# Who issues the loads of three tables: one queue for V, another for gates and activations

## The chip, the cores and the metric

One core of a Trainium2 chip runs the whole program. The metric is the device time of one execution in microseconds, as the median over runs. The core has a tensor engine (PE), a vector engine (DVE), an activation engine (ACT), a general one (POOL) and a sync engine (SP). SP, ACT and POOL issue transfers here, each into a queue of its own; sixteen DMA engines work these queues off. In the profile q1 is SP's queue, q10 is ACT's and q0 is POOL's.

## The reference

The reference is one inference step of a small backbone of two layers, over 128 context tokens and 512 latent tokens of width 1024, in float32. Each layer mixes tokens (a gated convolution with a recurrent scan in the first, attention in the second) and then runs a channel mixer called PEER, which is the part that matters here. For each token, 8 heads pick 16 of 16384 experts each, with a gate value per pick; an expert is a row of table U and a row of table V:

```python
s1, i1 = lax.top_k(s[:, :, 0], PEER_TOPK)
s2, i2 = lax.top_k(s[:, :, 1], PEER_TOPK)
...
sc, pos = lax.top_k(cand, PEER_TOPK)
eidx = jnp.take_along_axis(cidx, pos, axis=-1)
gate = jax.nn.softmax(sc, axis=-1).astype(h.dtype)
...
a = jax.nn.gelu(jnp.einsum('td,tkd->tk', xi, u_tab[ei]), approximate=False)
return jnp.einsum('tk,tkd->td', gi * a, v_tab[ei])
```

U and V are 64 MB each in a layer (16384 rows of 1024 float32).

## The kernel before

`peer` (line 1156) is called once for each layer. It splits the 640 tokens in two ways. The first 256 tokens (`GATHERED = 2` tiles of 128) are done by gathering: POOL fetches the picked rows of U and V with indirect DMAs, 128 rows of 4 KB at a time, 256 such picks of U and 256 of V in a layer. DVE multiplies a U row with the token and sums (`meet`, line 1610), ACT applies GELU to eight of these dots at once (`activate`, line 1486), DVE multiplies with the gates (`weights`, line 1615) and adds the V rows by their weights (`add_row`, line 1628). Six U rows and six V rows are held at a time; a slot's next gather is issued when its row is used.

The other 384 tokens are done densely, in two parts of 128 steps (`STEPS = 128`; a step is one tile of 128 experts).

In the first part PE multiplies all of U with the tokens, one tile of 128 experts a step (`dots_of`, line 1370). ACT applies GELU (`gelu`, line 1446) and stores the tile, 128 experts by 384 tokens, to the DRAM table `act_rows` (`store_acts`, line 1451). Beside this the gate values of the picked experts are spread out into a dense table, experts by tokens, and stored by ACT to the DRAM table `gate_rows` (`gates_out`, line 1480).

In the second part, for each tile `k` of 128 experts, DVE multiplies the tile's activations with its gates (`weigh`, line 1635, semaphore `weighed`), and PE multiplies the result with the tile's V rows into six PSUM banks (line 1417; six products a tile, two records each in the profile), and counts `tile_done`. Everything that this reads comes from DRAM in blocks:

- V, 2 tiles a block, 1024 KB, into four slots (`v_in`, line 1300). 64 blocks.
- activations, 4 tiles a block, 768 KB, into two buffers (`w_in`, line 1293): even blocks into the arena, odd blocks into `mod_scale`. 32 blocks. Rows of 1536 bytes. A buffer is free again when PE has done the tiles that were in it.
- gates, 8 tiles a block, 1536 KB, into two buffers (`g_in`, line 1283). 16 blocks. The layout makes this 24 runs of 512 bytes for each of 128 partitions. A buffer is free when DVE has weighed its tiles.

All three are issued by SP, in one loop over V's blocks `n`. Before V's block `n`, a gate block is issued if `n % 4 == 0` and an activation block if `n % 2 == 0`; so the order in SP's queue is gates, activations, V, V, activations, V, V, and again. SP waits in this order too: gates wait for `weighed`, activations for `tile_done`, V for `tile_done` of the tiles that were in its slot, four blocks earlier. The first gate block also waits until all gates of the first part are stored; V's block 2 waits until PE has left the first part (`dots_full`), since its slot lies where U was.

DVE and ACT go through one list of steps `i` that goes on from the first part: at step `i`, DVE does `weigh(i - 126)`, then `weights`, then 6/5 of a `meet` and 6/5 of an `add_row` on average (`pace`, line 1127: `116 + 6 * (i - STEPS + 1) // 5` picks by step `i`). ACT at step `i` does the `activate` that belongs to the picks of step `i - 1`, and in the second part nothing else. Both engines work strictly in the order of their lists.

Of the kernel before, what the change touches and what calls it, by code (L numbers as in the profile page):

```python
# [1100 lines left out]
STEPS = 4 * STAGE  # L1101
# [54 lines left out]
def peer(nc, s, m, a, l):  # L1156
# [88 lines left out]
    with phase(nc, f"q_full q_out s_full s_out keys_full keys_out w_landed*2 late_landed*2 u_landed*{U_SLOTS} u_ready dots_full "  # L1245
# [3 lines left out]
        @block.sync  # L1249
        def _(sp):  # L1250
            def load_u(i):
                for q in range(4):
                    sp.dma_start(u_raw[32 * q:32 * q + 32, i % U_SLOTS], u_dense[i, q])\
                        .then_inc(S.u_landed[i % U_SLOTS], 16)

            def load_w(dst, n, sem):
                for q in range(4):
                    sp.dma_start(dst[32 * q:32 * q + 32], quarter(a.peer_w_q[l], n, q)).then_inc(sem, 16)

            for n in range(2):  # L1260
                load_w(late_slots[n], n, S.late_landed[n])
            for n in range(2, LOADS):
                sp.wait_ge(S.q_full, 4 * (n - 1))
                load_w(slots[n % 2], n, S.w_landed[n % 2])
            for n in range(2, LOADS):
                sp.wait_ge(S.q_full, CHUNKS + 4 * (n - 1))
                load_w(late_slots[n % 2], n, S.late_landed[n % 2])
            sp.wait_ge(S.q_full, CHUNKS + 12)
            for i in range(U_SLOTS):
                load_u(i)  # L1270
            for i in range(U_SLOTS, TILES):
                sp.wait_ge(S.u_ready, i - U_SLOTS + 1)
                load_u(i)

            for n in range(TILES // VBLOCK):
                if n % 4 == 0:
                    g = n // 4
                    if g == 0:
                        for b in range(2):
                            sp.wait_ge(S.gates_stored[b], 16 * TG // 2)  # L1280
                    if g >= 2:
                        sp.wait_ge(S.weighed, GBLOCK * (g - 1))
                    sp.dma_start(g_in[:, g % 2].rearrange("p g i t -> p g (i t)"),
                                 m.gate_rows[0:TG, :, g * GBLOCK:(g + 1) * GBLOCK, :].rearrange("g j i t -> j g (i t)"))\
                        .then_inc(S.g_landed[g % 2], 16)
                if n % 2 == 0:
                    w = n // 2
                    if w >= 2:
                        sp.wait_ge(S.tile_done, ABLOCK * (w - 1))
                    for b in range(ACT_SLOTS):  # L1290
                        upto = TILES if w >= 2 else ABLOCK * (w + 1)
                        sp.wait_ge(S.act_stored[b], 16 * (upto // ACT_SLOTS))
                    sp.dma_start(w_in[w % 2],
                                 m.act_rows[w * ABLOCK:(w + 1) * ABLOCK, :, 0:ND].rearrange("k j t -> j k t"))\
                        .then_inc(S.w_in_landed[w % 2], 16)
                if n == 2:
                    sp.wait_ge(S.dots_full, TILES)
                if n >= V_SLOTS:
                    sp.wait_ge(S.tile_done, VBLOCK * (n - V_SLOTS + 1))
                sp.dma_start(v_in[n % V_SLOTS], v_dense[n]).then_inc(S.v_landed[n % V_SLOTS], 16)  # L1300
# [121 lines left out]
        @block.scalar  # L1422
        def _(act):
            def query_out(c, late):
                at = c + CHUNKS * late
                act.wait_ge(S.q_full, at + 1)
                if at >= 2:
                    act.wait_ge(S.s_full, at - 1)
                n = ND if late else N0
                nc.scalar.activation(q_cur[:, c % 2, 0:n], m.ps[:, c % 2, 0:n], ACT.Copy).then_inc(S.q_out, 1)  # L1430

            def scores_out(c, late):
                act.wait_ge(S.s_full, c + CHUNKS * late + 1)
                t0, t1 = (GATHERED, T) if late else (0, GATHERED)
                src = m.ps[:, 2 + c % 2, 0:(t1 - t0) * P].rearrange("p (t n) -> p t n", n=P)
                nc.scalar.activation(scores[:, t0:t1, c // 2, c % 2], src, ACT.Copy).then_inc(S.s_out, 1)

            def softmax(t):
                act.wait_ge(S.soft_ready, t + 1)
                nc.scalar.activation(gate, gate, ACT.Exp).then_inc(S.exp_ready, 1)  # L1440

            def gelu(i):
                act.wait_ge(S.dots_full, i + 1)
                if i >= ACT_SLOTS:
                    act.wait_ge(S.act_stored[i % ACT_SLOTS], 16 * (i // ACT_SLOTS))
                nc.scalar.activation(act_out[:, i % ACT_SLOTS], m.ps[:, i % 4, 0:ND], ACT.Gelu)\  # L1446
                    .then_inc(S.gelu_done, 1)

            def store_acts(i):
                act.wait_ge(S.gelu_done, i + 1)  # L1450
                act.dma_start(m.act_rows[i, :, 0:ND], act_out[:, i % ACT_SLOTS])\
                    .then_inc(S.act_stored[i % ACT_SLOTS], 16)

            def choice_out(t):
                act.wait_ge(S.choice_full, t + 1)
                if t >= 1:
                    act.wait_ge(S.hot_ready, GROUPS * t)
                nc.scalar.activation(chosen, m.ps[:, 4, 0:3 * P].rearrange("p (s t) -> p s t", s=3), ACT.Copy)\
                    .then_inc(S.choice_out, 1)

            def apply_gate(n):
                act.wait_ge(S.hot_ready, n + 1)
                for tok in range(HOT):
                    one, at = hot_i[:, n % 2, tok], n % GROUPS * HOT + tok
                    e = nc.scalar.activation(one, one, ACT.Copy, scale=chosen[:, 2, at:at + 1])  # L1465
                e.then_inc(S.gated, 1)

            def gates_out(n):
                g = n // 2
                for half in range(2):  # L1470
                    act.wait_ge(S.gates_full, 2 * n + half + 1)
                    if n % 2 == 0 and half == 0 and g >= 2:
                        act.wait_ge(S.gates_stored[g % 2], 16 * (g // 2))
                    at = n % 2 * HOT + half * 4
                    nc.scalar.activation(gates[:, g % 2, :, at:at + 4].rearrange("p i t -> p t i"),  # L1475
                                         m.ps[:, 6 + half, :].rearrange("p (t i) -> p t i", t=4), ACT.Copy)\
                        .then_inc(S.gates_out, 1)
                if n % 2 == 1:
                    act.wait_ge(S.gates_out, 2 * n + 2)
                    act.dma_start(m.gate_rows[g], gates[:, g % 2]).then_inc(S.gates_stored[g % 2], 16)  # L1480

            def activate(half):
                act.wait_ge(S.dotted, 8 * half + 8)
                if half >= 2:
                    act.wait_ge(S.weight_ready, half - 1)
                nc.scalar.activation(active[:, half % 2], dots[:, half % 2], ACT.Gelu).then_inc(S.gelu_ready, 1)  # L1486

            for g in range(4):
                act.wait_ge(S.keys_full, g + 1)
                nc.scalar.activation(keysT[:, 4 * g:4 * g + 4], m.ps[:, 4 + g, :].rearrange("p (c n) -> p c n", n=P),  # L1490
                                     ACT.Copy).then_inc(S.keys_out, 1)
            for at in range(2 * CHUNKS):
                query_out(at % CHUNKS, at // CHUNKS)
                if at >= 1:
                    scores_out((at - 1) % CHUNKS, (at - 1) // CHUNKS)
                if at == CHUNKS + 4:
                    softmax(0)
            scores_out(CHUNKS - 1, 1)
            softmax(1)
            for i in range(LAST):  # L1500
                if i < STEPS:
                    for n in groups_at(i - 3):
                        gates_out(n)
                    gelu(i)
                    store_acts(i)
                    if decode_at(i) is not None and decode_at(i)[1] == 0:
                        softmax(GATHERED + decode_at(i)[0])
                    if decode_at(i - 3) is not None and decode_at(i - 3)[1] == 2:
                        choice_out(decode_at(i - 3)[0])
                    for n in groups_at(i - 1):  # L1510
                        apply_gate(n)
                for half in halves_by(i - 1):
                    activate(half)

# [689 lines left out]
```

## Time and profile before

| | us |
|---|---|
| median of 3 runs | 4857.65 |
| lowest and highest | 4847.53, 4859.39 |
| the profiled execution | 4848.87 |
| its span, first to last instruction | 4847.0 |
| PE busy in the span | 4338.9 (90%) |
| DVE busy | 3063.9 (63%) |
| POOL busy | 1396.0 (29%) |
| ACT busy | 920.8 (19%) |

The profile is of one execution. The span is shorter than the execution's time by 1.9 us, which lie around it. PE's share of 90% is an average over the whole program. The second part of the mixer lies at 1819 to 2543 us in the first layer and at 4096 to 4816 us in the second. A row of a timeline gives the start, the duration, the engine, the line, the tensors and how many instructions are merged; in brackets stands how long the engine was idle before it and what ended that. "PEclk" is the clock that was granted to PE, 1.00 being 2.4 GHz and 0.50 being 1.2 GHz. The DMA share is the mean busy share of the sixteen DMA engines; packets overlap, so that it can be over 1.

### The profile page before, as it was taken

Reading aid. Unit: us, or ns where it says so; the run is one execution under the profiler, and the core shown is the slowest. Engines: PE = TensorE matmul, PEld = TensorE weight load, DVE = VectorE, ACT = ScalarE, POOL = GpSimd, SP = SyncE. Lnnn points to the kernel's source line nnn. Section 1 sums busy time; section 2 is a strip of 40 time slices with the busy share of each in tenths; the row PEclk is TensorE's granted clock in tenths of the full one; section 3 lists DMA queues with packets and bytes.
Section 4 is the critical chain, followed back from the end, with each engine's and each line's share of the span. In section 5 each row is a group of like instructions: output and inputs, shape, how many; then the busy total and the mean of one; then the engine's idle time right before and its main releaser. Section 6 shows DMA issues by size and latency. Waiting matters only on the chain. (4 is left out here: it accounts for less than half of the span.)

```text
span 4847.0 us, 44244 instructions
## 1 busy us (share of the span) xinstructions
PE 4338.9 (90%) x14942; PEld 2440.8 (50%) x14942; DVE 3063.9 (63%) x5509; ACT 920.8 (19%) x1966; POOL 1396.0 (29%) x1300
## 2 busy tenths in 40 slices
PE   7997668988999998999997799798899999999997
PEld 2545564745566563444443444564466655444443
DVE  2004673789989876566552444488898987566565
ACT  1002221111334450000001143110143543000000
POOL 0001630124111244454430332022311134454452
PEclk9999878999999999999998889899999999999998
DMA  4117014679888899999972400658988999999996
GB/s 165 70 35 214 12 40 99 149 210 322 229 236 245 267 353 390 382 392 383 391 293 83 130 1 18 143 144 244 288 245 227 257 284 368 389 386 391 384 391 225
DMA packets 639152, 1147.92 MB, mean 237 GB/s; under 512 B 53540, under 2 KB 425380, under 8 KB 632648
## 3 DMA queue, kind: packets, MB, share of 16 engines
q1 hardware_dynamic: 445040, 507.40, 34.9%
q0 software_dynamic: 148032, 537.01, 31.5%
q10 hardware_dynamic: 45856, 100.69, 5.7%
q8 instruction: 120, 1.97, 0.2%
q14 instruction: 104, 0.85, 0.1%
HBM read 1040.78 MB, written 104.14 MB: 236 GB/s over the span
## 5 line engine op out<-in xcount | busy, mean ns | idle before, releaser
L1370 PE MATMUL ps<-hT,arena 128*128 128x384 f32 x4096 | 1377.8, 495 | 121.1 <-DVE arena L1601 120.6
L1370 PEld LDWEIGHTS ps<-hT,arena 128*128 128x128 f32 x4096 | 780.0, 193 | 666.3 <-DVE arena L1601 115.5
L1310 POOL DMA_INDIRECT arena<-in_peer_v,small x512 | 548.4, 1071 | 1444.8 <-DVE mod_shift L1628 1354.0
L1306 POOL DMA_INDIRECT arena<-in_peer_u,small x512 | 592.0, 1156 | 796.2 <-DVE tail L1610 454.3
L1417 PE MATMUL ps<-arena 128*128 128x512 f32 x1536 | 695.3, 614 | 92.2 <-DMA arena<-in_peer_v 92.2
L1417 PE MATMUL ps<-arena,mod_scale 128*128 128x512 f32 x1536 | 664.4, 592 | 0.0
L1628 DVE SCALAR_TENSOR_TENSOR mod_shift<-arena,tail,mod_shift 128x1024 f32<-128x1024 f32 x508 | 651.8, 1283 | 12.1 <-DVE h L1573 1.0
L1610 DVE CUSTOM_DVE_ANT_0 arena<-arena,h 128x1024 f32<-128x1024 f32 x512 | 617.3, 1215 | 15.5 <-DMA arena<-in_peer_u,small 12.6
L1417 PEld LDWEIGHTS ps<-arena 128*128 128x128 f32 x1536 | 301.0, 198 | 484.8 <-issue 482.9
L1417 PEld LDWEIGHTS ps<-arena,mod_scale 128*128 128x128 f32 x1536 | 291.8, 190 | 367.4 <-issue 366.9
L1601 DVE STREAM_TRANSPOSE arena<-arena 128x1024 f32<-128x1024 f32 x256 | 317.7, 1241 | 166.5 <-PE ps L1370 124.3
L1635 DVE TENSOR_TENSOR arena<-arena 128x384 f32<-128x384 f32 x128 | 71.2, 557 | 540.4 <-DMA arena<-act_rows 540.4
L1446 ACT ACTIVATE arena<-ps 128x384 f32<-128x384 f32 x256 | 125.4, 490 | 978.2 <-PE ps L1370 978.2
L1349 PE MATMUL ps<-hT,arena 128*128 128x256 f32 (+1 forms) x1024 | 291.4, 439 | 10.0 <-DMA arena<-in_peer_w_q 10.0
L1486 ACT ACTIVATE tail<-tail 128x8 f32<-128x8 f32 x64 | 13.3, 207 | 1341.0 <-DVE tail L1610 1336.5
L1465 ACT ACTIVATE arena<-arena,h 128x128 f32<-128x128 f32 x768 | 234.9, 388 | 38.8 <-ACT arena L1446 38.8
L1349 PEld LDWEIGHTS ps<-hT,arena 128*128 128x128 f32 x1024 | 193.7, 194 | 82.9 <-DMA arena<-in_peer_w_q 10.4
L542 PE MATMUL ps<-hT,arena 128*128 128x512 f32 x384 | 198.5, 599 | 2.2 <-PEq L70 2.2
L1387 PEld LDWEIGHTS ps<-arena,mod_scale 128*128 128x128 f32 x1536 | 186.6, 192 | 25.4
L1475 ACT ACTIVATE arena<-ps 128x512 f32<-128x512 f32 x192 | 185.7, 1064 | 16.8 <-PE ps L1387 16.8
L1387 PE MATMUL ps<-arena,mod_scale 128*128 128x128 f32 x1536 | 187.0, 275 | 0.0
L251 PE MATMUL ps<-hT,silu_c 128*2 128x128 f32 x1152 | 138.3, 281 | 42.8 <-DMA hT<-in_w_mod 42.2
(270 smaller groups left out, 3929.6 us busy)
## 6 DMA issues: line engine op xcount, KB each, us to landing
arena<-in_peer_u SPq DMA_DIRECT2D x1024, 128.0 KB, 5.5
arena<-in_peer_v SPq DMA_DIRECT2D x128, 1024.0 KB, 12.3
act_rows<-arena ACTq DMA_DIRECT2D x256, 192.0 KB, 5.2
gate_rows<-arena ACTq DMA_DIRECT2D x48, 1024.0 KB, 7.7
arena<-gate_rows SPq DMA_DIRECT2D x32, 1536.0 KB, 40.6
hT<-in_w_mod SPq DMA_DIRECT2D x144, 256.0 KB, 3.7
arena<-in_peer_w_q SPq DMA_DIRECT2D x64, 512.0 KB, 14.9
arena<-act_rows SPq DMA_DIRECT2D x32, 768.0 KB, 20.3
```

The lines of the kernel that those rows point to most:

```text
L542: pe.matmul(m.ps[:, b, :], lhsT, m.hT[:, k, 0:512], start=first, stop=end)
L1306: pool.indirect_dma_start(u_rows[:, p % U_ROWS], None, u_table, at).then_inc(m.u_landed[p % U_ROWS], 16)
L1310: pool.indirect_dma_start(v_rows[:, p % V_ROWS], None, v_table, at).then_inc(m.v_landed[p % V_ROWS], 16)
L1349: mm = pe.matmul(m.ps[:, c % 2, 0:end - first], w[:, k, c % 4 * P:(c % 4 + 1) * P], m.hT[:, k, first:end], start=(k == 0), stop=(k == KD - 1))
L1370: mm = pe.matmul(m.ps[:, i % 4, 0:ND], u_turned[:, i % 2, k], m.hT[:, k, N0:N], start=(k == 0), stop=(k == KD - 1))
L1387: mm = pe.matmul(m.ps[:, 6 + half, c * P:(c + 1) * P], hot_j[:, n % 2, tok], hot_i[:, n % 2, tok], start=True, stop=True)
L1417: mm = pe.matmul(m.ps[:, o, :], w_in[k // ABLOCK % 2][:, k % ABLOCK, t * P:(t + 1) * P], v_in[v % V_SLOTS][:, k % VBLOCK, half * 512:(half ...
L1465: e = nc.scalar.activation(one, one, ACT.Copy, scale=chosen[:, 2, at:at + 1])
L1475: nc.scalar.activation(gates[:, g % 2, :, at:at + 4].rearrange("p i t -> p t i"), m.ps[:, 6 + half, :].rearrange("p (t i) -> p t i", t=4), ...
L1601: dve.transpose(u_turned[:, i % 2].rearrange("p c (m a) -> p m c a", m=4), u_raw[:, i % U_SLOTS].rearrange("p m (c b) -> p m c b", b=32)). ...
L1610: dve.tensor_tensor_reduce(row, row, m.h[:, p // P], 1.0, 0.0, ALU.mult, ALU.add, dots[:, half % 2, j:j + 1]).then_inc(S.dotted, 1)
L1628: dve.scalar_tensor_tensor(y, row, by, y, ALU.mult, ALU.add).then_inc(S.dve_added, 1)
```

## The change

The loads of gates and of activations move from SP's loop to ACT. ACT gets two functions, `load_gates` and `load_acts`, with the same waits and the same transfers as before, on semaphores of the same names. It calls them in its list of steps, behind the last GELU and store of the first part (step 127, `done == 0`): gates 0, activations 0, gates 1, activations 1. After that, at `done`, a multiple of 8, it issues the gate block `done // 8 + 1`, and at `done`, a multiple of 4, the activation block `done // 4 + 1`, ahead of the `activate` of that step. SP's loop keeps V alone; the wait for the stored gates stays in front of its first block, since that block's slot lies where the gates were built.

```diff
@@ the second part in SP's program @@
             for n in range(TILES // VBLOCK):
-                if n % 4 == 0:
-                    g = n // 4
-                    if g == 0:
-                        for b in range(2):
-                            sp.wait_ge(S.gates_stored[b], 16 * TG // 2)
-                    if g >= 2:
-                        sp.wait_ge(S.weighed, GBLOCK * (g - 1))
-                    sp.dma_start(g_in[:, g % 2].rearrange("p g i t -> p g (i t)"),
-                                 m.gate_rows[0:TG, :, g * GBLOCK:(g + 1) * GBLOCK, :].rearrange("g j i t -> j g (i t)"))\
-                        .then_inc(S.g_landed[g % 2], 16)
-                if n % 2 == 0:
-                    w = n // 2
-                    if w >= 2:
-                        sp.wait_ge(S.tile_done, ABLOCK * (w - 1))
-                    for b in range(ACT_SLOTS):
-                        upto = TILES if w >= 2 else ABLOCK * (w + 1)
-                        sp.wait_ge(S.act_stored[b], 16 * (upto // ACT_SLOTS))
-                    sp.dma_start(w_in[w % 2],
-                                 m.act_rows[w * ABLOCK:(w + 1) * ABLOCK, :, 0:ND].rearrange("k j t -> j k t"))\
-                        .then_inc(S.w_in_landed[w % 2], 16)
+                if n == 0:
+                    for b in range(2):
+                        sp.wait_ge(S.gates_stored[b], 16 * TG // 2)
                 if n == 2:
                     sp.wait_ge(S.dots_full, TILES)
                 if n >= V_SLOTS:
                     sp.wait_ge(S.tile_done, VBLOCK * (n - V_SLOTS + 1))
                 sp.dma_start(v_in[n % V_SLOTS], v_dense[n]).then_inc(S.v_landed[n % V_SLOTS], 16)
@@ ACT's program @@
+            def load_gates(g):
...
+                if g >= 2:
+                    act.wait_ge(S.weighed, GBLOCK * (g - 1))
+                act.dma_start(g_in[:, g % 2].rearrange("p g i t -> p g (i t)"),
...
+            def load_acts(w):
+                if w >= 2:
+                    act.wait_ge(S.tile_done, ABLOCK * (w - 1))
...
+                act.dma_start(w_in[w % 2],
...
@@ ACT's list of steps @@
                     for n in groups_at(i - 1):
                         apply_gate(n)
+                done = i - STEPS + 1
+                if done == 0:
+                    for g in range(2):
+                        load_gates(g)
+                        load_acts(g)
+                if done > 0 and done % GBLOCK == 0 and done // GBLOCK + 1 < TILES // GBLOCK:
+                    load_gates(done // GBLOCK + 1)
+                if done > 0 and done % ABLOCK == 0 and done // ABLOCK + 1 < TILES // ABLOCK:
+                    load_acts(done // ABLOCK + 1)
                 for half in halves_by(i - 1):
                     activate(half)
```

## Rows read from the trace of the kernel before

**Rows 1.** The page's slices, 40 of 121 us each.

```profile
DMA  4117014679888899999972400658988999999996
GB/s 165 70 35 214 12 40 99 149 210 322 229 236 245 267 353 390 382 392 383 391 293 83 130 1 18 143 144 244 288 245 227 257 284 368 389 386 391 384 391 225
```

**Rows 2.** Waits: engine, line, what for: us in total, times, longest.

```profile
DVE arena L1635 <- DMA arena<-act_rows: 540.4, 32, 19.5
...
PE ps L1417 <- DMA arena<-in_peer_v: 92.2, 24, 12.3
...
DVE mod_scale L1635 <- DMA mod_scale<-act_rows: 15.1, 2, 7.7
```

**Rows 3.** Stretches: length; busy PE, PEld, DVE, ACT, POOL; PEclk, DMA share, GB/s.

```profile
1877.40:1920.30 42.90, 41.45 (x97) 18.17 (x97) 25.23 (x37) 0.21 (x1) 20.36 (x18) 1.00 1.04 390
...
1965.90:2010.10 44.20, 44.17 (x97) 19.44 (x98) 27.16 (x40) 0.42 (x2) 21.44 (x19) 0.93 1.02 384
2010.10:2056.00 45.90, 41.35 (x97) 18.05 (x96) 25.47 (x38) 0.21 (x1) 23.29 (x20) 0.97 1.01 376
2056.00:2102.50 46.50, 43.66 (x96) 18.98 (x96) 27.90 (x40) 0.21 (x1) 23.54 (x20) 0.95 1.04 392
...
2460.70:2501.90 41.20, 41.20 (x98) 18.24 (x97) 28.51 (x41) 0.21 (x1) 19.11 (x16) 1.00 1.00 364
```

**Rows 4.** DMA queues, 1848 to 1864 us: packets, MB, busy share.

```profile
q0 software_dynamic: 1500, 5.46, 88.0%
q1 hardware_dynamic: 1499, 0.77, 16.1%
```

**Rows 5.** DMA queues, 1828 to 1832 us.

```profile
q1 hardware_dynamic: 428, 1.64, 102.7%
```

**Rows 6.** Timeline of SP.

```profile
1804.48 17.03 SPq L1293 DMA_DIRECT2D arena<-act_rows  x1
...
1827.27 2.45 SPq L1283 DMA_DIRECT2D arena<-gate_rows  x1
1853.97 8.86 SPq L1293 DMA_DIRECT2D arena<-act_rows  x1
```

**Rows 7.** Timeline of DVE, first layer.

```profile
1828.35 0.56 DVE L1635 TENSOR_TENSOR arena<-arena 128x384 f32<-128x384 f32 x1 [14.86 <-DMA arena<-act_rows]
...
1842.27 0.58 DVE L1635 TENSOR_TENSOR mod_scale<-mod_scale,arena 128x384 f32<-128x384 f32 x1
...
1845.11 0.58 DVE L1635 TENSOR_TENSOR mod_scale<-mod_scale,arena 128x384 f32<-128x384 f32 x1
...
1874.72 0.56 DVE L1635 TENSOR_TENSOR arena<-arena 128x384 f32<-128x384 f32 x1 [17.78 <-DMA arena<-act_rows]
```

**Rows 8.** Timeline of PE, first layer, and its first tiles of the second.

```profile
1831.02 22.92 PE L1417 MATMUL ps<-arena 128*128 128x512 f32 x48 [12.33 <-DMA arena<-in_peer_v]
...
1877.39 20.84 PE L1417 MATMUL ps<-arena 128*128 128x512 f32 x48 [2.86 <-DMA arena<-in_peer_v]
...
1965.93 23.73 PE L1417 MATMUL ps<-arena 128*128 128x512 f32 x48 [4.21 <-DMA arena<-in_peer_v]
1989.49 20.76 PE L1417 MATMUL ps<-arena,mod_scale 128*128 128x512 f32 x48
...
4106.04 23.75 PE L1417 MATMUL ps<-arena 128*128 128x512 f32 x48 [10.58 <-DMA arena<-in_peer_v]
```

**Rows 9.** Line 1283 (issue ns, first and last start); landing of issues.

```profile
L1283 SPq DMA_DIRECT2D arena<-gate_rows x32: 392/791/2472, 1804.0 to 4735.4; - x32
...
arena<-in_peer_v SPq DMA_DIRECT2D x128, 1024.0 KB, 12.3
...
arena<-gate_rows SPq DMA_DIRECT2D x32, 1536.0 KB, 40.6
```

**Rows 10.** Timeline of ACT at the parts' border; its stores (line 1451).

```profile
1819.24 0.33 ACTq L1451 DMA_DIRECT2D act_rows<-arena  x1
...
L1451 ACTq DMA_DIRECT2D act_rows<-arena x256: 325/326/372, 1018.9 to 4096.0; - x128
```

More of the change, by code:

```diff
@@ L1480, in gates_out @@
                     act.dma_start(m.gate_rows[g], gates[:, g % 2]).then_inc(S.gates_stored[g % 2], 16)
+            def load_gates(g):
+                if g == 0:
+                    for b in range(2):
+                        act.wait_ge(S.gates_stored[b], 16 * TG // 2)
+                if g >= 2:
+                    act.wait_ge(S.weighed, GBLOCK * (g - 1))
+                act.dma_start(g_in[:, g % 2].rearrange("p g i t -> p g (i t)"),
+                              m.gate_rows[0:TG, :, g * GBLOCK:(g + 1) * GBLOCK, :].rearrange("g j i t -> j g (i t)"))\
+                    .then_inc(S.g_landed[g % 2], 16)
+            def load_acts(w):
+                if w >= 2:
+                    act.wait_ge(S.tile_done, ABLOCK * (w - 1))
+                for b in range(ACT_SLOTS):
+                    upto = TILES if w >= 2 else ABLOCK * (w + 1)
+                    act.wait_ge(S.act_stored[b], 16 * (upto // ACT_SLOTS))
+                act.dma_start(w_in[w % 2],
+                              m.act_rows[w * ABLOCK:(w + 1) * ABLOCK, :, 0:ND].rearrange("k j t -> j k t"))\
+                    .then_inc(S.w_in_landed[w % 2], 16)
             def activate(half):
```

## The prediction

> **What bounds the kernel now.** I read the slices of the page first, then the waits, then the two second parts of the mixer (one per layer) in stretches of eight tiles, then single instructions and queues. The slices show two long plateaus, six slices of 121 us at the end of each layer, in which the DMA engines are busy at 9 tenths or more and move 382 to 393 GB/s [rows 1]. These are the stretches that the change touches; nothing else of the kernel is changed. The waits name two parties there: PE stands 92.2 us in all for V, and DVE stands 540.4 us for the activation table in its arena buffer, against 15.1 us for the one in mod_scale [rows 2]. It is tempting to read the first as the price that the change gives back. Whether it can be given back depends on what the DMA engines do meanwhile, so the stretches decide.
>
> Cut at the starts of PE's blocks of eight tiles, the first layer's stretches have a DMA share of 1.04 at 390 or 391 GB/s, and last 42.9 to 46.5 us. Five of the thirteen lie below that: the pair at 1965.90 and 2010.10 with 1.02 and 1.01, another such pair (44.0 and 46.4 us long) and one of 1.03 at the end [rows 3]. The share goes over 1 because packets overlap; the highest that it holds is 1.04, and I take that as full. All thirteen, from 1877.4 to 2460.7, take 583.3 us, 44.9 us each. PE alone needs 41.2 us for eight tiles: that is the last stretch of [rows 3], in which it never waits. So for thirteen of sixteen blocks the transfers are the slower party, by some 3 us, and PE's wait for V is how that shows. A wait at a full queue is not a wait that another queue removes.
>
> What eight tiles ask of the DMA engines, from single windows. Beside gate loads, gathers take 88.0% of 16 us for 5.46 MB and gates 16.1% for 0.77 MB, with 1500 packets of one queue to 1499 of the other [rows 4]. A gather is 512 KB (0.524 MB): 5.46 MB cost 14.1 us, so one costs 1.35 us. A gate load is 1536 KB (1.57 MB): 0.77 MB cost 2.58 us, so one costs 5.3 us. V alone moves 1.64 MB in 4 us at 102.7% [rows 5]: 1024 KB cost 2.6 us, four of them 10.5, and two activation loads of 768 KB by the same price 3.9. Gathers by the code are 6/5 of a row in a step, twice: 19.2 in eight tiles, 25.9 us. The sum is 45.6 us of share, over 1.04 that is 43.9 us. The mean of 44.9 has about 1 us of slack in it, and that is all that a different order of the same bytes can win.
>
> **The change part by part.** The bytes, their number of packets, PE's and DVE's instructions are the same. What changes is order and issuer.
>
> *V leaves the shared queue.* Now the order is: activations odd, V, V, gates, activations even, V, V. SP hands over the gates at 1827.27, the even activations (for the arena buffer) at 1853.97, and hangs there 8.86 us before the next V [rows 6]; DVE gets the activations at 1874.72 after 17.78 us of idling [rows 7], PE its V at 1877.39 after 2.86 us [rows 8]. Gates take 40.6 us to land at the median [rows 9]: they alternate with gathers packet for packet, and all behind them waits. After the change V is issued as soon as PE frees a slot, up to eight tiles ahead, and should land before PE asks. PE's 92.2 us for V go to nearly nothing. What is late next is the activation load, still behind the gates in its own queue: DVE weighs late, and PE waits for `weighed` instead. Price of the exchange per stretch: 43.9 us of transfers remain against 41.2 us of PE, so a stall of about 3 us stays. Bounds: 0 us won if the share is already full, 92.2 us less the two waits at the parts' starts (12.33 and 10.58 us [rows 8]), 69.3 us, if it were not. I take the row nearest to it, the DMA share, and hence only the idle that it shows: the five stretches below 1.04 lose 44.2 x 0.02/1.04 + 45.9 x 0.03/1.04 + 44.0 x 0.02/1.04 + 46.4 x 0.03/1.04 + 44.1 x 0.01/1.04 = 0.85 + 1.32 + 0.85 + 1.34 + 0.42 = 4.8 us a layer. That idle comes from PE being late with freed tiles after a stall at a halved clock (granted mean 0.93 in the stretch before it); with V and gates further ahead the queues have work then. I count half of it as won: -2.4 us a layer.
>
> The Trainium skill speaks against the change: "DMA: Bandwidth & Descriptors", section "Issuing engines are not separate DMA queues", says that transfers started by several engines run on the same DMA engines, and that spreading them saves only the sequencers' issue time. By it the sum would be 0 instead of -2.4 us a layer. The share of 1.04 agrees.
>
> *The first loads start later.* SP issued the first gates at 1804.0 [rows 9] and the activations at 1804.48 [rows 6], while PE was still in the first part. ACT comes to its new block only behind the last GELU and its store, at 1819.24 + 0.33 = 1819.6 [rows 10]. V's first two loads take the earlier place. Landing of the first activations was 1828.35 [rows 7]. The work in front of them grows by four V loads, 10.5/1.04 = 10.1 us, at most: 1838.4. At least it is 0 later. PE began at 1831.0 [rows 8], after the change at 1831 to 1839. I take 8 us later. Yet the DMA engines were busy all that time with V that had to come anyway, so PE begins late with V already there, and loses its 3 us stalls until it is where it was: the queue's total sets the end, the late start costs 0. If that cover fails it costs 8 us a layer.
>
> *The second gates and activations.* ACT issues them at once behind the first, and the activations for tiles 4 to 7 now stand behind 1536 KB of gates, which they did not. DVE's four steps from the first landing last until 1842.27, 13.9 us [rows 7]; gates at 5.3 us alone to 32.8 us beside gathers (3072 packets of 512 B at 1499 per 16 us [rows 4]), then 2 us of activations, make them land 7 to 35 us after the first. PE has 20.8 us of work from the first four tiles [rows 8]. Cost 0 to 14 us; DVE, once stalled, stops the gathers, and gates then run at their own 5.3 us, so I take the low end: 0.
>
> *Waits on ACT.* ACT now waits for freed tiles and holds while its queue is full, as SP did for 8.86 us [rows 6]. Behind it stand the GELUs of the gathers' dots, one for eight rows, and behind each of them DVE's `weights`. By the pace (6/5 rows a step, eight to a GELU) one falls into the two steps in which DVE could still go on at steps 24, 64 and 104 only, three times a layer; DVE's step is 2.84 us [rows 7]. Cost 0 to 3 x 2 x 2.8 = 17 us a layer; gates drain meanwhile, so I take 0. Issues on ACT itself are 64 of 0.33 us [rows 10] on an engine with nothing else to do there. SP's and POOL's other work is not moved.
>
> *Sum.* Two layers: -2 x 2.4 = -5 us. Profiled execution 4848.87 us, after 4844 us. The median of the runs shown is 4857.65, 8.8 us above the profiled one, so the forecast is 4852 us.
>
> **The rivals.** *PE is set free* (4788 us): the stalls were head-of-line blocking and nothing else, and 69.3 us go: 4857.65 - 69.3. For it: the landing of 40.6 us, PE's wait named V. Against it: eight tiles would have to pass in 41.2 us, 16.75 MB (390 GB/s x 42.9 us) at 407 GB/s with the gates in it, where only V alone shows 409 [rows 5]. Between it and the forecast stands a milder case: all 4.8 us of idle come back, and the steadier stalls spare PE the halved clock, some 3 us in three stretches (23.73 against 20.76 us [rows 8]): -2 x (4.8 + 9) = -28, 4830 us.
>
> *The activations come late* (slower). In the new queue gates compete with two others. One packet in turn each, 3072 gate packets beside gathers and V need 32.8 us plus the V that comes in that time, 10.1 us: 43 us, and 45 with the activations behind them. It decides from the point where this passes the 41.2 us of PE and the DMA engines run dry of gathers, because DVE stands: then every stretch pays 45 + 1.2 (weighing and start) - 44.9 = about 1.3 us and the gathers' restart, 1 to 2 us more: 3 x 15 x 2 = 90 us, 4948 us; paid only at the start it is the 8 us twice, 4874 us. The Trainium skill, same page, section "Queues, rings and completion order", states that each DMA engine goes round its queues packet by packet; were both other queues never empty, gates would get one turn in three. The 1500 to 1499 packets agree for two queues; for three no row here shows it. Against a large loss: while gates are in the way the share is 1.04, and a DVE that stands makes them faster.
>
> *The change does not take V out of the way*: SP's issue could be held up by ACT's full queue. Then V lands late as now, 4857 us. Against: ACT's stores were issued in 325 to 372 ns each, also while SP hung for 17.03 us at 1804.48 [rows 6, 10].
>
> **How the numbers follow.** Forecast, within 15 us of before (with V held up too): 0.55. Milder gain 0.18, PE set free 0.07. Late start not made up 0.12, late activations all through 0.08. 0.3% of 4857.65 is 14.6 us, about what a measurement of this kernel can tell from no change. Faster 0.25, same 0.55, slower 0.20. The likeliest case alone spans 4843 to 4867. The range for 8 in 10 leaves out the two far ends: 4820 to 4886.
>
> **What would show it.** Right: PE's wait for V near 0, its stalls put down to DVE's weighing (line 1635 now); DVE's wait moved from arena to mod_scale activations (15.1 us now); V landing in under its 12.3 us [rows 9]; DMA share in the stretches still 1.04, their length 43 to 46 us; PE's first tile 5 to 10 us later. Wrong: stretches of 41.2 us (PE is free), a share clearly under 1.03 in the stretches (order cost transfers), or bytes per second above 395.

## The result and the profile after

The changed kernel takes 5038.68 us at the median, the kernel before 4857.62 us: a ratio of 1.0376 (95% interval 1.0347 to 1.0405). It is 181 us slower. I had forecast 4852 us and a range of 4820 to 4886, so the prediction was wrong. The profiled execution took 5025.62 us, 176.8 us over that of before.

The page's slices after, as [rows 1]: the plateaus of the second parts are longer and lower (at most 365 GB/s in a slice, where it was up to 392).

```profile
DMA  4117016589888999899972400659988899999995
GB/s 159 67 42 206 4 38 138 147 253 285 245 235 243 321 361 338 325 344 343 345 263 80 126 1 17 138 167 291 263 260 224 236 346 365 342 345 342 346 340 206
```

The waits after, as [rows 2] (line 1647 is the weighing, line 1400 the product with V):

```profile
DVE mod_scale L1647 <- DMA mod_scale<-act_rows: 631.0, 30, 26.6
...
PE ps L1400 <- DVE mod_scale L1647: 199.7, 28, 14.2
...
DVE arena L1647 <- DMA arena<-act_rows: 68.0, 4, 25.9
...
PE ps L1400 <- DVE arena L1647: 40.4, 2, 20.3
```

PE's wait for V is gone, all 92.2 us of it. In its place PE waits 240.1 us for weighed tiles, and DVE's wait has moved from the arena's activations, which are now first behind nothing, to the odd ones in mod_scale, which now stand behind gates. So far it is what the prediction said would take the wait's place, and among its signs of being right: PE's wait for V near 0, V landing in 10.2 us instead of 12.3, DVE's wait moved to mod_scale. The sign that failed is the next one, the DMA share.

The stretch from the first block of four tiles to the start of the last, first and second layer (columns as in [rows 3]). The kernel before:

```profile
1831.00:2522.50 691.50, 656.02 (x1489) 287.59 (x1490) 416.46 (x586) 3.76 (x18) 330.81 (x289) 0.97 1.03 384
4106.00:4795.60 689.60, 655.72 (x1489) 287.43 (x1490) 416.12 (x586) 3.76 (x18) 330.78 (x289) 0.97 1.03 384
```

The kernel after:

```profile
1840.50:2615.60 775.10, 668.71 (x1489) 292.29 (x1490) 415.86 (x586) 3.76 (x18) 335.38 (x289) 0.93 0.92 338
4205.60:4972.40 766.80, 673.47 (x1489) 293.86 (x1490) 416.60 (x586) 3.76 (x18) 335.20 (x289) 0.93 0.93 341
```

This is the view on which the account rests. Length times DMA share is 712 us before and 713 us after in the first layer: the same transfers take the same engine time. After the change the DMA engines are about a tenth less busy, and the stretch is as much longer. The two stretches are longer by 83.6 and 77.2 us, and PE stands 20.33 and 20.0 us before its first tile, against 12.33 and 10.58 [rows 8]: 160.8 + 17.4 = 178 us, against 176.8 us between the two profiled executions.

Where the idle time lies, by one stretch of eight tiles, from the landing of one odd activation block to the next, 1912 to 1966 (53.6 us, one of the longer ones; the mean is 775.1 / 15.5 = 50.0 us, before 691.5 / 15.5 = 44.6):

```profile
1912.00:1918.00 6.00, 5.43 (x7) 2.31 (x8) 5.87 (x10) 0.00 (x0) 2.57 (x2) 0.50 0.10 24
1918.00:1924.00 6.00, 6.00 (x15) 2.67 (x14) 6.00 (x9) 0.00 (x0) 4.78 (x5) 0.95 0.87 300
1924.00:1930.00 6.00, 6.00 (x15) 2.67 (x14) 6.00 (x9) 0.00 (x0) 4.78 (x5) 1.00 0.98 312
1930.00:1960.00 30.00, 26.99 (x63) 11.61 (x61) 8.73 (x12) 0.21 (x1) 10.60 (x11) 0.99 1.04 397
1960.00:1966.00 6.00, 0.00 (x0) 0.00 (x0) 0.40 (x1) 0.00 (x0) 0.00 (x0) 0.50 0.93 355
```

And what the engines do there (timeline of DVE, POOL and ACT):

```profile
1911.96 0.56 DVE L1647 TENSOR_TENSOR mod_scale<-mod_scale,arena 128x384 f32<-128x384 f32 x1 [21.99 <-DMA mod_scale<-act_rows]
...
1915.13 1.96 POOL L1293 DMA_INDIRECT arena<-in_peer_v,small  x1 [22.71 <-DVE mod_shift L1640]
...
1922.54 0.37 ACTq L1471 DMA_DIRECT2D arena<-gate_rows  x1
1936.43 2.50 ACTq L1481 DMA_DIRECT2D mod_scale<-act_rows  x1
...
1965.60 0.56 DVE L1647 TENSOR_TENSOR mod_scale<-mod_scale,arena 128x384 f32<-128x384 f32 x1 [25.28 <-DMA mod_scale<-act_rows]
```

When the odd activations land at 1911.96, they are nearly the last thing in any queue. Only the end of the even activations behind them is still to come (63 packets of ACT's queue from 1912 to 1918); V's queue moves nothing in these 6 us. The gathers that were in flight came in while DVE stood for 21.99 us, and POOL may issue no more until DVE has used rows. So the DMA engines are nearly empty (share 0.10 for 6 us) until the gather of 1915.13 and its followers arrive, and are below full until about 1930, when the gates issued at 1922.54 run. These had to wait for four weighed tiles, 10.6 us after the landing. The next odd activations, behind those gates, reach DVE 43.1 us after the gates were issued.

In the kernel before, V stood behind the same gates. When the activations landed at 1874.72 [rows 7], V was still to come and covered DVE's restart: in the 4 us from 1872 to 1876, SP's queue alone fills the engines (packets, MB, share), and they stay full for the next 23 us (columns as in [rows 3]):

```profile
q1 hardware_dynamic: 520, 1.63, 104.8%
...
1875.00:1898.00 23.00, 20.61 (x48) 9.23 (x49) 22.87 (x34) 0.21 (x1) 15.23 (x13) 1.00 1.04 397
```

### The profile page after: what moved, and what is told of

Read it like the earlier page. It is cut to its first block and busy times, and to the rows that moved or that the text cites. A ratio compares the mean times of both kernels' runs of the same rounds, so it can differ in the third digit from the quotient of the medians.

```text
span 5023.8 us, 44246 instructions
## 1 busy us (share of the span) xinstructions
PE 4364.4 (87%) x14942; PEld 2453.4 (49%) x14942; DVE 3065.1 (61%) x5509; ACT 920.8 (18%) x1966; POOL 1404.4 (28%) x1300
## 5 line engine op out<-in xcount | busy, mean ns | idle before, releaser
L1400 PE MATMUL ps<-arena,mod_scale 128*128 128x512 f32 x1536 | 721.5, 633 | 199.7 <-DVE mod_scale L1647 199.7
L1400 PE MATMUL ps<-arena 128*128 128x512 f32 x1536 | 667.7, 595 | 40.4 <-DVE arena L1647 40.4
L1640 DVE SCALAR_TENSOR_TENSOR mod_shift<-arena,tail,mod_shift 128x1024 f32<-128x1024 f32 x508 | 651.7, 1283 | 12.1 <-DVE h L1585 1.0
L1400 PEld LDWEIGHTS ps<-arena,mod_scale 128*128 128x128 f32 x1536 | 310.5, 204 | 610.1 <-issue 383.9
L1647 DVE TENSOR_TENSOR mod_scale<-mod_scale,arena 128x384 f32<-128x384 f32 x128 | 71.3, 557 | 631.0 <-DMA mod_scale<-act_rows 631.0
L1370 PEld LDWEIGHTS ps<-arena,mod_scale 128*128 128x128 f32 x1536 | 186.7, 192 | 25.3
## 6 DMA issues: line engine op xcount, KB each, us to landing
arena<-in_peer_v SPq DMA_DIRECT2D x128, 1024.0 KB, 10.2
arena<-gate_rows ACTq DMA_DIRECT2D x32, 1536.0 KB, 35.1
```

Source lines behind the costliest of these rows:

```text
L1370: mm = pe.matmul(m.ps[:, 6 + half, c * P:(c + 1) * P], hot_j[:, n % 2, tok], hot_i[:, n % 2, tok], start=True, stop=True)
L1400: mm = pe.matmul(m.ps[:, o, :], w_in[k // ABLOCK % 2][:, k % ABLOCK, t * P:(t + 1) * P], v_in[v % V_SLOTS][:, k % VBLOCK, half * 512:(half ...
L1640: dve.scalar_tensor_tensor(y, row, by, y, ALU.mult, ALU.add).then_inc(S.dve_added, 1)
```

## The experiments

Three theories at first. ORDER: the odd activations stand behind gates, and that costs. THREE QUEUES: V in a queue of its own takes turns from the gates. ISSUER: ACT's waits and long issues hold up what is behind them. Later came CYCLE (each us by which the gates wait for weighed tiles lengthens every stretch) and GAP (the loss is the time in which the DMA engines have nothing to do when DVE restarts). All times below are medians; ratios are to the kernel before on the same chip. "Loop" is the two stretches from PE's first block of four tiles to the start of its last, added.

| run | us | ratio (95% interval) | loop, us | DMA share in it |
|---|---|---|---|---|
| before (profiled execution) | 4857.6 | | 1381.1 | 1.03, 1.03 |
| changed | 5038.7 | 1.0376 (1.0347 to 1.0405) | 1541.9 | 0.92, 0.93 |
| e1 activations before gates | 4902.8 | 1.0119 (1.0103 to 1.0135) | 1413.1 | 1.01, 1.01 |
| e2 gates alone on ACT | 4859.8 | 1.0027 (1.0016 to 1.0038) | 1372.8 | 1.02, 1.02 |
| e3 activations alone on ACT | 4851.8 | 1.0004 (0.9993 to 1.0014) | 1369.4 | 1.03, 1.03 |
| e4 first blocks by SP | 5039.0 | 1.0396 (1.0381 to 1.0411) | 1573.6 | 0.92, 0.93 |
| e5 gates alone, first by SP | 4847.5 | 0.9986 (0.9977 to 0.9996) | 1364.9 | 1.03, 1.03 |
| e6 three gate buffers | 4902.4 | 1.0097 (1.0082 to 1.0112) | 1419.0 | 1.00, 1.01 |
| e7 e1, loads two steps later | 4967.1 | 1.0237 (1.0222 to 1.0252) | 1462.7 | 0.98, 0.97 |
| e8 gates two tiles later | 5035.7 | 1.0382 (1.0365 to 1.0399) | 1544.9 | 0.94, 0.94 |
| e9 three V blocks held | 4916.0 | 1.0125 (1.0103 to 1.0147) | 1430.2 | 0.99, 0.99 |
| e10 two V blocks held | 4934.5 | 1.0160 (1.0135 to 1.0185) | 1443.7 | 0.99, 0.98 |

**e1**, the order in ACT's queue turned round (at the start too: gates 0, activations 0, activations 1, gates 1):

```diff
-                if done > 0 and done % GBLOCK == 0 and done // GBLOCK + 1 < TILES // GBLOCK:
-                    load_gates(done // GBLOCK + 1)
                 if done > 0 and done % ABLOCK == 0 and done // ABLOCK + 1 < TILES // ABLOCK:
                     load_acts(done // ABLOCK + 1)
+                if done > 0 and done % GBLOCK == 0 and done // GBLOCK + 1 < TILES // GBLOCK:
+                    load_gates(done // GBLOCK + 1)
```

> The changed kernel, but ACT issues the activation block ahead of the gate block wherever both fall on one step (and at the start gates 0, activations 0, activations 1, gates 1). V stays alone on SP's queue. Theory ORDER (the odd activations land 42 us after the gates in front of them were issued; DVE stands 25 us of every eight tiles for them, gathers dry up and the DMA engines go idle): DVE's 631 us for the mod_scale activations fall under 100 us, the DMA share in the stretches of eight tiles goes back from 0.92 to 1.02 or more, and the time falls by 140 to 190 us to 4850 to 4900 us; the even activations now stand behind gates, as in the kernel before. Theory THREE QUEUES (V in a queue of its own takes turns from gates, whatever the order): gates still land late, time stays within 40 us of 5039. Theory ISSUER (ACT's waits and full queue hold up the work behind them): time stays within 40 us of 5039, since ACT waits as often.

4902.8 us: 136 of the 181 us are back, by two blocks changing places. ORDER's own figures are narrowly missed (107.3 us of waiting for mod_scale instead of under 100, share 1.01 instead of 1.02, 4903 instead of at most 4900). DVE's wait for mod_scale falls from 631.0 us, that for the arena's activations rises to 475.3. DVE still stands for activations behind gates nearly as long as in the kernel before (540.4), so standing there is not the cost by itself. What may be different is what follows: behind the even activations the next gates need no tile of the block that has just landed. This run does not show that by itself. THREE QUEUES and ISSUER, which forecast no change, fall as main causes.

**e2** and **e3**, one table on ACT, the other back on SP, in the old order:

```diff
@@ e2, ACT at done == 0, and no load_acts later; SP issues activations, V, V @@
                     for g in range(2):
                         load_gates(g)
-                        load_acts(g)
@@ e3, ACT at done == 0, and no load_gates later; SP issues gates, V, V, V, V @@
                     for g in range(2):
-                        load_gates(g)
                         load_acts(g)
```

> The changed kernel, but the activation blocks go back to SP's queue with V, in the old order (activations, V, V); ACT issues the gates alone. Three queues are busy, but nothing stands behind gates. Theory ORDER: DVE's waits for activations fall from 700 us to under 150, PE's waits in the second parts (240 us now) to under 60; the DMA engines are full again and set the pace of about 44 us for eight tiles: 4815 to 4860 us, the fastest of the four. Theory THREE QUEUES: gates beside two other queues land later than their next use, 43 us or more, DVE stands for gates: over 4950 us. Theory ISSUER: half of ACT's issues are gone, so about half of the 181 us: 4930 to 4970 us.

> The changed kernel, but the gate blocks go back to SP's queue with V, in the old order (gates, V, V, V, V); ACT issues the activations alone. Theory ORDER: activations stand behind nothing, DVE's waits for them fall to under 150 us; V stands behind gates as in the kernel before, and PE waits for V some 50 to 100 us: 4830 to 4880 us. Theory THREE QUEUES: the same three queues are busy as in the changed kernel, but gates and V share one: it says about the time before, 4858 us, too. Theory ISSUER: ACT's waits for freed tiles and its issues are still there, only the gates are gone: 4930 us or more.

Both are at the time of before, within 0.3%. In both DVE now stands for gates (370.7 and 423.5 us): another table is last, and the time is nearly the same; the DMA share is 1.02 and 1.03. ORDER's range holds in both, but e2 is not the fastest, as it said, and PE's waits there are 109.5 us, not under 60. THREE QUEUES had the same time for e3, so e3 does not tell the two apart; e2 does, with over 4950 us forecast. The gates alone on a queue do come late, as THREE QUEUES says (landing, the median in the last column):

```profile
arena<-gate_rows ACTq DMA_DIRECT2D x32, 1536.0 KB, 58.0
```

58.0 us against 40.6 [rows 9]; but nothing stands behind them. ISSUER predicted 4930 us and more in both, and falls again.

**e4**, the late start by itself:

```diff
+                if n in (0, 2, 4):
+                    if n != 2:
+                        g = n // 4
+                        sp.dma_start(g_in[:, g % 2].rearrange("p g i t -> p g (i t)"),
...
+                    if n < 4:
+                        w = n // 2
...
+                        sp.dma_start(w_in[w % 2],
...
-                if done == 0:
-                    for g in range(2):
-                        load_gates(g)
-                        load_acts(g)
```

> The changed kernel, but the first two gate and the first two activation blocks are issued by SP at the old places among V's first blocks; all later ones by ACT as changed. Measures the late start by itself (PE's first tile came 20.3 us after the first part's end, 12.3 us before the change). Theory that the start is 8 us a layer and the loop is not bound by the DMA engines any more, so that it is paid in full: 10 to 20 us faster than the changed kernel, 5019 to 5029. Rival, as the prediction had it, that a late start is made up: within 5 us of 5039. If the start were the main loss, 4900 or less.

PE's first tile came 8 us earlier in the first layer and 6 in the second, and the median did not move: 5039.0. In the profiled execution, which is 14 us above the median, the loop is longer instead, by 32 us; why is not shown. The theory that the start is paid in full misses, the rival holds. The later start is not where the loss is.

**e5**, e2 with the first gate block issued by SP at its old place:

```diff
+                    sp.dma_start(g_in[:, 0].rearrange("p g i t -> p g (i t)"),
+                                 m.gate_rows[0:TG, :, 0:GBLOCK, :].rearrange("g j i t -> j g (i t)"))\
+                        .then_inc(S.g_landed[0], 16)
...
-                    for g in range(2):
-                        load_gates(g)
+                    load_gates(1)
```

> The run with the gates alone on ACT, but the first gate block is issued by SP at its old place ahead of V's first block; ACT issues the second and all later ones. Theory: in that run the stretches are bound by the DMA engines (share 1.04) and only its start was 10 us a layer later (22.4 against 12.3 us of PE standing), so an early first block gives back 10 to 20 us of its 4860: 4838 to 4852 us, slightly under the kernel before. Rival, a late start is made up in a part that the DMA engines bound: within 5 us of 4860.

A ratio of 0.9986 against e2's 1.0027, some 20 us. PE stands 7 and 5 us less at the starts (22.44 to 15.4, 21.6 to 16.9 us), and the loop is 8 us shorter: here, where the DMA engines are full, an earlier start is not eaten up by the loop, as it was in e4. This version is under the kernel before by 0.1%, with an interval that excludes 1 (0.9977 to 0.9996).

**e6**, a third gate buffer, so that gates go out four tiles earlier, still ahead of the odd activations:

```diff
-                if g >= 2:
-                    act.wait_ge(S.weighed, GBLOCK * (g - 1))
+                if g >= 3:
+                    act.wait_ge(S.weighed, GBLOCK * (g - 2))
...
-                if done > 0 and done % GBLOCK == 0 and done // GBLOCK + 1 < TILES // GBLOCK:
-                    load_gates(done // GBLOCK + 1)
...
+                if done > 0 and done % GBLOCK == ABLOCK and done // GBLOCK + 2 < TILES // GBLOCK:
+                    load_gates(done // GBLOCK + 2)
```

> The changed kernel with a third gate buffer (in the transposed inputs, which nobody reads in the second part), so that ACT issues a gate block four tiles earlier, right behind the even activations, with no wait for weighed tiles of the block at hand. The odd activations still stand behind gates. Theory CYCLE (the changed loop is a ring: odd activations land, DVE weighs four tiles in 11 us, only then may the gates be issued, the odd activations stand behind them and land 43 us after; the DMA engines run empty in the 11 us): the ring is cut, DMA share back to 1.02 or more, 4850 to 4900 us. Theory ORDER alone (standing behind gates costs, whenever they are issued): over 4980 us. Theory THREE QUEUES: within 40 us of 5039.

4902.4 us, and the share is 1.00 and 1.01. The odd activations stand behind gates as in the changed kernel, and three quarters of the loss are gone. ORDER alone falls, and so does THREE QUEUES. CYCLE comes near, but neither its range (to 4900) nor its share (1.02) is reached; e8 decides on it. The reading that what matters is whether the queues hold something when DVE goes again agrees with this run; e9 and e10 test it.

**e7**, e1 with ACT's loads two steps later, behind `activate`:

```diff
+                due = done - 2
...
                 for half in halves_by(i - 1):
                     activate(half)
+                if due > 0 and due % ABLOCK == 0 and due // ABLOCK + 1 < TILES // ABLOCK:
+                    load_acts(due // ABLOCK + 1)
+                if due > 0 and due % GBLOCK == 0 and due // GBLOCK + 1 < TILES // GBLOCK:
+                    load_gates(due // GBLOCK + 1)
```

> The run with the activations ahead of the gates on ACT (4903 us, 51 over before), but ACT issues all blocks after the first two pairs two steps later and behind that step's GELU, so that no wait for a freed tile holds up a GELU that DVE still needs (41.7 us of DVE standing for ACT there, 6 times). Theory ISSUER for the remainder: that wait goes, 4860 to 4885 us. Theory that the remainder is the later start (9 to 11 us a layer) and the DMA engines' idle time: within 12 us of 4903.

A miss for both: DVE's 41.7 us of waiting for ACT are gone from the waits, and the run is some 60 us slower than e1, with a share of 0.98 and 0.97. Later loads leave the queues emptier; that reading agrees with GAP, but was not tested by itself.

**e8**, the gates' wait longer by two tiles:

```diff
-                    act.wait_ge(S.weighed, GBLOCK * (g - 1))
+                    act.wait_ge(S.weighed, GBLOCK * (g - 1) + 2)
```

> The changed kernel, but ACT's gate block waits for two more weighed tiles (5.7 us by DVE's step of 2.84 us). Theory CYCLE: every stretch of eight tiles is longer by the 5.7 us, 14 stretches a layer: 100 to 170 us slower than the changed kernel, 5140 to 5210 us. Theory that the wait for gates has slack, or that the queues' shares set the pace: within 30 us of 5039.

5035.7 us, no change, as the other theory said. CYCLE falls: there is no ring in which each us of the gates' wait is a us of the stretch. The gates are issued some 6 us later and land in 29.0 us instead of 35.1. The likely reason is that in those two tiles DVE works and the gathers keep the DMA engines busy, so that the gates have less beside them later. ISSUER gets a further blow: DVE's waits for ACT rise from 14.6 to 96.6 us in this run, and the time does not.

**e9** and **e10**, V made later:

```diff
                     sp.wait_ge(S.tile_done, VBLOCK * (n - V_SLOTS + 1))
+                if n >= 3 and n % 4 in (0, 1, 3):
+                    sp.wait_ge(S.weighed, GBLOCK * ((n - 3) // 4) + ABLOCK + 1)
                 sp.dma_start(v_in[n % V_SLOTS], v_dense[n]).then_inc(S.v_landed[n % V_SLOTS], 16)
```

In e10 the set is `(0,)`.

> The changed kernel, but SP holds back three of every four V blocks (those of tiles 8m+6, 8m+8 and 8m+10) until tile 8m+4 has been weighed, that is until the odd activations have landed and DVE goes again. Nothing is taken away and V comes later. Theory GAP (in every stretch the odd activations are the last thing in any queue, because V no longer stands behind the gates; when they land the DMA engines run empty for 4 us and at 0.8 to 0.95 of their share for some 10 us more until DVE's restart has brought gathers, and that idle time is the whole loss: the same share-weighted 713 us of transfers in 775 us instead of 691): three V blocks of 2.6 us fill the gap, share 0.92 to about 1.0, time 4870 to 4960 us. Theory ORDER alone (it is the wait of the odd activations behind gates that costs): gates get through quicker with less V beside them, but V now comes late: within 30 us of 5037 or slower.

> The same with the hold at the block of tile 8m+8 only; the block of 8m+10, behind it in SP's order, is held with it, the one of 8m+6 goes early. Two V blocks of 2.6 us are left for the gap instead of three. Theory GAP: between the run before and the changed kernel, nearer to the former: 4890 to 4980 us. Theory ORDER alone: within 30 us of 5037.

A wait is added, nothing is taken away, and the kernel is faster by 123 us with three blocks held and by 104 with two. The loop of e9:

```profile
1840.70:2556.40 715.70, 663.16 (x1488) 289.94 (x1489) 421.13 (x590) 3.76 (x18) 338.30 (x289) 0.96 0.99 368
4149.20:4863.70 714.50, 661.98 (x1488) 289.61 (x1489) 421.36 (x590) 3.76 (x18) 335.40 (x289) 0.96 0.99 368
```

Share 0.99 instead of 0.92, 368 GB/s instead of 338. V that PE does not need yet, kept for the moment of DVE's restart, is what the old queue had kept by accident. Both runs lie in GAP's ranges, and two blocks give less than three. One thing comes with it: V that moves into the gap is no longer beside the gates, and the next odd activations reach DVE 35.9 us after the gates' issue at the mean, instead of 40.0. These are two sides of one move; ORDER alone had expected no gain from it, since V would come late, but PE has no wait for V in e9.

## Why the prediction was wrong

*The bound.* The kernel before is bound by the DMA engines in these parts; that held. Three other orders with a share of 1.02 or 1.03 (e2, e3, e5) take 1365 to 1373 us of loop against 1381, whoever waits for what: at best half a us a stretch less, where I had given a different order about 1 us to win. And the work is the same in all twelve kernels: in the first layer the loop is 684 to 790 us long, but length times share lies between 698 and 728 us. (Two readings of the plateaus were loose: the first slice of each has 353 and 368 GB/s, the others 382 to 392; and two stretches at 1.04 have 392 GB/s.)

*V's wait.* Its price was rightly put near nothing: 92.2 us of waiting went, and no time was won. In e2 PE never waits for V, in e3 75.3 us, at nearly the same time.

*The step that failed* is in "V leaves the shared queue": that the idle time comes from PE being late after a halved clock, and "with V and gates further ahead the queues have work then". The second half is the other way round; whether the small idle time of the kernel before comes from the clock, no run tests. V far ahead means that V has already come; the transfers are the same, and what is done early is missing later (share 0.10 at DVE's restart, 0.92 over the loop). I took the share of 1.04 for a property of the bytes, while it was one of the order. The term of -2.4 us a layer was +83.6 and +77.2 us.

*The rival "the activations come late"* had the mechanism. It put 43 us on the gates beside two queues and 45 with the activations behind them. Measured are 35.5 us for these gates (median 35.1) and 43.1 until DVE has the activations (1922.54 to 1965.60). In a window of 18 us inside it, 1938 to 1956, the gates took turns with the gathers, and with V while there was V (packets, MB, share):

```profile
q0 software_dynamic: 1189, 4.34, 61.2%
q1 hardware_dynamic: 531, 2.08, 29.5%
q10 hardware_dynamic: 1186, 0.71, 13.0%
```

From 1941 to 1945, while a block of V is under way, the three have 195 packets (V), 193 (gathers) and 193 (gates). That agrees with the Trainium skill, "DMA: Bandwidth & Descriptors", section "Queues, rings and completion order", on turns by packet, now for three queues too. I priced the rival at 1.3 us and 1 to 2 us for the gathers' restart, 3 us a stretch. Measured are 83.6 us over 15.5 stretches, 5.4 us each. The restart was the mis-sized term: 6 us at a share of 0.10 and more below full after it. The sum also had 1.2 us of weighing and start where the next gates leave only 10.6 us after the landing; e8 shows that this wait is no price by itself, only the empty time in it. And I gave the rival 0.08, because "a DVE that stands makes them faster": the gates did land sooner than its 43 us, but a DVE that stands also drains the gathers that would have covered the restart.

*The late start*: 8 us later as forecast (20.33 against 12.33; 9.4 in the second layer), and free in the changed kernel (e4). But e2 and e5 show that where the engines are full, the start does count. My reason for calling it free was that the queue's total sets the end; so the reason was wrong even where the sum was right.

*ACT's waits*: taken at 0 of a possible 17 us a layer; DVE stood 14.6 us for ACT in all. *The second gates and activations*: no stall at the second block of four tiles, as forecast.

What stays open: e1 and e6 end 51 and 47 us above before. The rows of their profiled executions show 32 and 38 us more of loop and 18 and 20 us more of start, but no run here removed these by themselves. e9 and e10, 57 and 75 us above before, still have 49 and 63 us more of loop: the held V did not give back all.

## What to carry to other kernels

If a stage is bound by the DMA engines, ask of a new order not who waits less, but what is still in the queues at the moment when the engine that releases further transfers goes again. Compare length times DMA share first: where it is the same, the longer version has idle transfer engines, and the time to look at is where they are idle. A block that is stuck behind another can be the reserve that covers that moment; setting it free empties the queues later. Which table should have a queue of its own these runs do not settle: gates alone and activations alone both end at the time of before, and the best version (e5, 0.9986) wins 0.1%.

## What was not expected of the hardware

An issue can hold the engine that makes it for long. ACT's row shows 21.71 us for the issue of one activation block behind a gate block of 3072 packets; the issue at 1904.06, of a block of the same size, took 0.46 us. That ACT's queue was full meanwhile is my reading; what is shown is the row:

```profile
2087.71 21.71 ACTq L1481 DMA_DIRECT2D mod_scale<-act_rows  x1
```

A gate block on its own queue beside two busy ones lands in 58.0 us at the median (e2), of which it occupies the engines for 5.3 us by the estimate in the prediction; in e8 it is 29.0 us at the median.
